# An eight-core hybrid diffusion step: the first norm's work in another order on VectorE and TensorE

**Profiler page.** The page is one execution under the profiler, slowest core; times in us unless marked ns, Lnnn a source line. Parts: engine busy times, 40 slices in busy tenths (PEclk is TensorE's granted clock), DMA queues, the critical chain, the costliest instruction groups (busy, mean ns, idle before and its releaser), DMA issues.

```text
span 1534.1 us, 19100 instructions; the slowest of 8 cores (1526.1 to 1534.1 us)
## 1 busy us (share of the span) xinstructions
PE 1478.2 (96%) x7755; PEld 1271.5 (83%) x7755; DVE 878.3 (57%) x1112; ACT 514.2 (34%) x817; POOL 500.7 (33%) x277
## 2 busy tenths in 40 slices
PE   5899999999999999999999999999998999998998
PEld 4688888888788888888888888888778899898898
DVE  6874335575752534435252443526757777768887
ACT  4211111321430312112121212122346688855554
POOL 0032223122122222222212121212218645635886
PEclk8999999999999999999999999999999999999999
DMA  9442232143031231313132231313212100016775
GB/s 290 157 124 109 83 110 83 69 139 122 14 124 69 83 110 56 123 41 124 42 104 88 83 110 56 123 42 101 63 55 63 49 16 29 29 45 217 244 241 164
DMA packets 45418, 153.09 MB, mean 100 GB/s; under 512 B 5522, under 2 KB 8084, under 8 KB 45332
## 3 DMA queue, kind: packets, MB, share of 16 engines
q1 hardware_dynamic: 45332, 151.88, 29.8%
HBM read 151.10 MB, written 0.75 MB: 99 GB/s over the span
## 4 chain that ended last, share of the span: by engine, by line
PE 81%; DVE 10%; ACT 3%; issue 3%; DMA 2%; POOL 1%; SPq 1%; DVEq 0%; ACTq 0%; POOLq 0%
PE ps L1069 68%; PE ps L1347 3%; DVE up_sq L1976 3%; PE ps L1277 3%; PE ps L1076 2%; PE ps L1366 1%; DVE w_hl L486 1%; DMA shift_rows<-in_mod_rows_dram 1%; PE ps L1325 1%; DMA w_raw<-in_wall_dram 1%; PE ps L1077 1%; PE ps L1300 1%; ACT w_hl L717 1%; POOL w_hl L486 1%; DVE up_sum L1971 1%
## 5 line engine op out<-in xcount | busy, mean ns | idle before, releaser
L1069 PE MATMUL ps<-h,w_hl 128*128 128x512 f32 x3168 | 732.9, 393 | 14.8 <-DVE h L1583 5.0
L1069 PEld LDWEIGHTS ps<-h,w_hl 128*128 128x128 f32 x3168 | 597.2, 189 | 144.3 <-DVE h L1522 9.0
L486 POOL TENSOR_TENSOR w_hl<-w_raw,w_hl 128x1024 fp32r<-128x1024 f32 (+3 forms) x149 | 375.1, 2522 | 952.5 <-ACT w_hl L717 952.3
L1069 PE MATMUL ps<-hid,w_hl 128*128 128x512 f32 x1536 | 350.1, 390 | 0.0
L1069 PEld LDWEIGHTS ps<-hid,w_hl 128*128 128x128 f32 x1536 | 288.3, 188 | 59.6
L717 ACT ACTIVATE w_hl<-w_raw 128x1024 fp32r<-128x1024 f32 (+3 forms) x188 | 189.8, 1019 | 432.8 <-PE ps L1069 310.3
L1474 DVE CUSTOM_DVE_ANT_0 mod_raw<-mod_raw,cond_row 128x1024 f32<-128x1024 f32 x80 | 176.9, 2212 | 67.9 <-ACT tmp L784 66.3
L1545 DVE SCALAR_TENSOR_TENSOR x<-ps,mod,x 128x1024 f32<-128x1024 f32 (+1 forms) x77 | 93.5, 1214 | 186.8 <-PE ps L1069 186.0
L1687 DVE SCALAR_TENSOR_TENSOR tmp<-ps,tmp 128x1024 f32<-128x1024 f32 x32 | 39.2, 1225 | 165.5 <-ACT tmp L824 165.5
L824 ACT ACTIVATE tmp<-ps 128x1024 f32<-128x1024 f32 x32 | 32.9, 1028 | 210.2 <-PE ps L1069 210.2
L1076 PE MATMUL ps<-h_own,w_hl 128*128 128x296 f32 x256 | 66.1, 348 | 6.8 <-POOL w_hl L486 3.9
(11 more groups left out here) (189 smaller groups left out, 1506.2 us busy)
## 6 DMA issues: line engine op xcount, KB each, us to landing
w_raw<-in_wall_dram SPq DMA_DIRECT2D x172, 512.0 KB, 4.6
mod_raw<-in_mod_rows_dram SPq DMA_DIRECT2D x80, 512.0 KB, 4.6
x<-in_x_t_dram SPq DMA_DIRECT2D x8, 512.0 KB, 10.5
scale_rows<-in_mod_rows_dram SPq DMA_DIRECT2D x8, 512.0 KB, 19.4
shift_rows<-in_mod_rows_dram SPq DMA_DIRECT2D x8, 512.0 KB, 19.2
w_raw<-in_wall_dram SPq DMA_DIRECT2D x8, 256.0 KB, 2.6
w_raw<-in_wall_dram SPq DMA_DIRECT2D x4, 384.0 KB, 4.9
mod_raw<-in_wall_dram SPq DMA_DIRECT2D x2, 512.0 KB, 19.6
```

The source lines that it names most:

```text
L486: eng.tensor_tensor(hl_of(b)[:, 1, 0:words], raw_of(b)[0][:, 0:words], hl_of(b)[:, 0, 0:words].bitcast(F32), ALU.subtract).then_inc(w_lo_d ...
L1069: ins = pe.matmul(out[:, half(z)], w[:, a, cols], src[:, b, k, half(z)], start=first and n == 0, stop=last and n == 2)
```

**Old kernel.**

| | before |
|---|---|
| runs shown | 1540.05, 1540.7, 1647.62 us; median 1540.7 us |
| profiled execution | 1535.93 us, span of its slowest core (core 4) 1534.1 us |
| spans of the eight cores | 1526.1 to 1534.1 us, granted TensorE clock 0.984 to 0.993 |
| core 4 over the span | TensorE 96% busy, VectorE 57%, ScalarE 34%, GpSimd 33% |
| first 90 us of core 4 | TensorE 66.65 us busy, granted clock 0.89 |
| from 90 us to the end | TensorE 1411.56 of 1444 us busy, granted clock 0.99 |

**Computes.**

```python
sh1, sc1, g1, sh2, sc2, g2 = jnp.split(jax.nn.silu(cond) @ P['mod_w'][i] + P['mod_b'][i],
                                       MOD_CHUNKS, axis=-1)
h = rmsnorm(x, P['norm1_g'][i]) * (1 + sc1) + sh1
...
bg, cg, xv = jnp.split(h @ w_in, 3, axis=-1)      # w_in is 1024 x 3072
```

**Change tried.** It rewrites the order of three things in this prologue, without changing what is computed.

- **VectorE.** `first_mods(j)` becomes `first_scale(j)` (one row sum, waiting for the scale rows only) and `first_shift(j)` (the other row sum and the two small steps). The reciprocal of the root comes between the two of tile 0. `first_scaled(0)` comes ahead of everything of tile 1, `first_low(0)` ahead of `split_lo` of block 1, `first_low(1)` ahead of block 2, and `first_low(2)` ahead of block 3. From tile 3 on, the scale sum of tile j stands between `first_scaled(j - 1)` and `first_low(j - 1)`.
- **TensorE.** `FIRST_ORDER` gets a third number: part 0 is the four matmuls with the high part of `h`, part 1 the two with its low part. Several units' part 0 come before their part 1. In the last tile the units are finished one after the other.
- **Identity products.** 30, 9 and 20 become 22, 6 and 10.

The numbers of row sums, scaled tiles, low parts, splits, matmuls and loads stay as they were.

```diff
--- before.py
+++ after.py
@@ -54,8 +54,11 @@
 UQ_HEADS = 4
 FIRST_UPS = 3
 FIRST_INS = 4
-FIRST_ORDER = [(0, 0), (1, 0), (0, 1), (1, 1), (0, 2), (1, 2), (2, 0), (2, 1), (2, 2), (0, 3), (1, 3), (2, 3)]
-FIRST_ORDER += [(j, i) for j in range(3, KT) for i in range(FIRST_INS)]
+FIRST_ORDER = [(0, 0, 0), (0, 0, 1), (0, 1, 0), (0, 1, 1)]
+for _tiles, _units in (((1,), (0, 1)), ((0, 1), (2,)), ((2,), (0, 1, 2)), ((0, 1, 2), (3,))):
+    FIRST_ORDER += [(k, i, part) for part in range(2) for k in _tiles for i in _units]
+FIRST_ORDER += [(k, i, part) for k in range(3, KT - 1) for part in range(2) for i in range(FIRST_INS)]
+FIRST_ORDER += [(KT - 1, i, part) for i in range(FIRST_INS) for part in range(2)]
 UQ_CHUNKS, UQ_WORDS = HEADS // UQ_HEADS, UQ_HEADS * QK
 
 
@@ -1060,11 +1063,10 @@
                 lo_ready(pe, b)
                 return hl_of(b)
 
-            def wide(out, w, cols, src, k, first, last, halves=(0, 1), low=None):
-
-                for n, (a, b) in enumerate(TERMS):
-                    if low is not None and b:
-                        pe.wait_ge(h_lo_done, low)
+            def wide(out, w, cols, src, k, first, last, halves=(0, 1), terms=range(3)):
+
+                for n in terms:
+                    a, b = TERMS[n]
                     for z in halves:
                         ins = pe.matmul(out[:, half(z)], w[:, a, cols], src[:, b, k, half(z)],
                                         start=first and n == 0, stop=last and n == 2)
@@ -1157,22 +1159,23 @@
             filled(ins, ("cond",))
             pe.wait_ge(ones_set, 1)
             pe.wait_ge(sq_done, 6)
-            for _ in range(30):
+            for _ in range(22):
                 pe.transpose(unit_ps(("mean", 0))[:, BANK:BANK + P], ident[:, :], ident[:, :])
             mean(("mean", 0), ACC[0])
-            for _ in range(9):
+            for _ in range(6):
                 pe.transpose(unit_ps(("in", 0))[:, 0:P], ident[:, :], ident[:, :])
             spread(("rstd", 0), all_tiles, INVERSE[0])
-            for _ in range(20):
+            for _ in range(10):
                 pe.transpose(unit_ps(("in", 0))[:, 0:P], ident[:, :], ident[:, :])
-            for k, i in FIRST_ORDER:
+            for k, i, part in FIRST_ORDER:
                 name = ("in", i)
-                pe.wait_ge(h_hi_done, k + 1)
-                if k == 0:
+                pe.wait_ge(h_lo_done if part else h_hi_done, k + 1)
+                if k == part == 0:
                     fill(name)
                     weights(i)
-                ins = wide(unit_ps(name), hl_of(i), tile_cols(k), h, k, k == 0, k == KT - 1, low=k + 1)
-                if k == KT - 1:
+                ins = wide(unit_ps(name), hl_of(i), tile_cols(k), h, k, k == 0, k == KT - 1,
+                           terms=(2,) if part else (0, 1))
+                if k == KT - 1 and part:
                     filled(ins, name)
             for s in range(FIRST_INS, BLOCKS_IN):
                 wide_unit(("in", s), s, free=h_free if s == BLOCKS_IN - 1 else None)
@@ -1556,14 +1559,16 @@
                 add_square()
             freed(dve, ("cond",))
 
-            def first_mods(j):
-
-                dve.wait_ge(scale_loaded[j], 16)
-                dve.wait_ge(shift_loaded[j], 16)
-                dve.tensor_tensor_reduce(scale_rows[:, j, :], scale_rows[:, j, :], cond_row[:, :], 1.0, 0.0, ALU.mult, ALU.add,
-                                         mod_acc[:, KT + j:KT + j + 1])
-                after(dve.tensor_tensor_reduce(shift_rows[:, j, :], shift_rows[:, j, :], cond_row[:, :], 1.0, 0.0, ALU.mult,
-                                               ALU.add, mod_acc[:, j:j + 1]))
+            def first_mod_sum(j, rows, loaded, m):
+                dve.wait_ge(loaded[j], 16)
+                return dve.tensor_tensor_reduce(rows[:, j, :], rows[:, j, :], cond_row[:, :], 1.0, 0.0, ALU.mult, ALU.add,
+                                                mod_acc[:, m:m + 1])
+
+            def first_scale(j):
+                first_mod_sum(j, scale_rows, scale_loaded, KT + j)
+
+            def first_shift(j):
+                after(first_mod_sum(j, shift_rows, shift_loaded, j))
                 pair, b0 = slice(j, j + KT + 1, KT), VEC["mod_b"][0]
                 after(dve.tensor_tensor(mod[:, pair], mod_acc[:, pair], vec[:, b0 + j:b0 + j + KT + 1:KT], ALU.add))
                 after(dve.scalar_tensor_tensor(gain[:, 0, j:j + 1], mod[:, KT + j:KT + j + 1], 1.0, col("norm1_g", j),
@@ -1583,25 +1588,29 @@
                 dve.scalar_tensor_tensor(h[:, 1, j, :], tmp[j % 2][:, :], mod[:, j:j + 1], h[:, 0, j, :].bitcast(F32),
                                          ALU.add, ALU.subtract).then_inc(h_lo_done, 1)
 
-            first_mods(0)
+            first_scale(0)
             invert(("mean", 0), root, NT)
-            first_mods(1)
+            first_shift(0)
+            first_scaled(0)
             split_lo(dve, 0)
-            first_scaled(0)
-            first_scaled(1)
+            first_scale(1)
             first_low(0)
             split_lo(dve, 1)
+            first_shift(1)
+            first_scaled(1)
+            first_scale(2)
             first_low(1)
             split_lo(dve, 2)
-            first_mods(2)
+            first_shift(2)
             first_scaled(2)
-            split_lo(dve, 3)
-            for j in range(2, KT):
-                if j + 1 < KT:
-                    first_mods(j + 1)
-                first_low(j)
-                if j + 1 < KT:
-                    first_scaled(j + 1)
+            for j in range(3, KT):
+                first_scale(j)
+                first_low(j - 1)
+                if j == 3:
+                    split_lo(dve, 3)
+                first_shift(j)
+                first_scaled(j)
+            first_low(KT - 1)
             count["t"] = count["h"] = KT
```

**Predicted.** VectorE sets when the front starts, TensorE its length from then on. The front's end 8.8 us earlier, less 1.0 for the clock, gives 7.8 off 1540.7: 1532.9, say 1533 us; range 1527 to 1539.

**Outcome.** The edit hardly moved the run time (-0.38%).

| | before | the change |
|---|---|---|
| median of six runs, all counted | 1540.42 us | 1535.55 us |
| median of the runs compared | 1540.27 us (5 runs) | 1534.74 us (4 runs) |
| ratio, 95% interval | | 0.9962, 0.9949 to 0.9976 |
| profiled execution | 1535.93 us, span 1534.1 | 1533.76 us, span 1531.9 |
| spans of the eight cores | 1526.1 to 1534.1 us | 1522.9 to 1531.9 us |

The change takes 0.38% off, 5.9 us with an interval of 3.7 to 7.9. The forecast was 7.8 us less and 1533 us, range 1527 to 1539. Direction and range held, and the size was 1.9 us too high in the middle. The parts of the sum were further off than that: three of the forecast's own signs inside the front missed, and the clock, which it had seen, cost more and at another place. Some executions, in which one die had a lower clock, are left out of all comparisons of times.

The account below looks back on a forecast made before the run.

Parts of the forecast that it names:

- What bounds the front: Up to unit 4's start at 88.06 us: VectorE sets when the front starts, TensorE how long it lasts from then.
- the marker: Start of unit 3's last six matmuls, 1.36 us before the front's end, which was forecast at 79.3 at full clock.
- The walk through tiles 1 and 2: VectorE and ScalarE steps from scaled product at 26.8 to tile 2's high part at 43.9, low part 45.2 against 49.83.
- The identity products: On TensorE: eight fewer start the sums over partitions 0.74 us earlier; the 3 and 10 fewer bring nothing.
- The clock term: In the front: low clock at tile 1's 12 matmuls costs 1.0 us, between bounds of 0 and 4.9.
- The base: The sum used core 4's timeline: squares summed at 22.21 us, end of the front at 88.06.
- The signs: First unit matmul at 29 to 30, tile 2's low part about 44, no TensorE hole from 44, unit 4 at 79 to 82.
- The sign against the clock step: In the front: a granted clock of 0.50 beyond 43 us would show the clock step wrong.
- the first rival: Clock stays low through the front: price 4.9 us, 3.9 gained, 1536.8 us; chance 0.20.
- The wait for the weight blocks: Rival at block 1's split: loads 2 us later cost 1.6 us, leaving 6.2 gained, 1534.5 us; chance 0.10.
- The gain was carried to the end: After 88 us the rest shifts equally; rival, gain lost later or order ineffective, 1540.7 us, chance 0.05.
- The clock did not stay low beyond the front: Rival from 43.9 us on: low clock through all 156 matmuls, 29 us slower, 1570 us; chance 0.03.

Follow-up runs that it names:

- again: After the change: the changed kernel rerun, ratio to before 0.9937, median 1532.6 us. After 30/6/10: that kernel rerun, ratio 0.9936, median 1531.4 us.
- 30/6/10: The changed kernel with 30 instead of 22 identity products ahead of the sums, 6 and 10 behind as in the change; time ratio to before 0.9918.

**Why the prediction was right or wrong.**

**What bounds the front: right.** VectorE's order sets when TensorE may run without a hole, and TensorE the length from there. From tile 2's high part to the marker it takes 34.18 us on the cores of the change (47.61 to 81.80 on core 2, 45.19 to 79.37 on core 3); the forecast had 150 x 0.227 = 34.0. The run with VectorE's order alone confirms who carries the gain. One sentence ahead of the prediction goes too far, though: the first 57 us do not hold almost all of TensorE's idle time. On core 4 it idles 23.35 us there and 32.5 us from 90 us on; what is true is that the change can reach only the first.

**The walk through tiles 1 and 2: right.** Scaled product to tile 2's high part: 17.1 forecast (26.8 to 43.9), 17.08 on core 2 and 17.09 on core 3. VectorE's new cycle: 5.36 forecast, and (70.24 - 59.51) / 2 = 5.37 between two low parts of core 2.

**The identity products: this step failed.** The forecast put the fewer products at "nothing, as long as the clock does not answer". It does answer. The forecast's own numbers held the warning: 22 products end 1.5 us before 23.16, at 21.7, and the sums start at 22.26. That is a gap of 0.6 us, and it is missing from the list of new holes (1.5, 1.4, 0.6, 2.7, 0.3 and 1.3 us are those behind the spread). The two profiles of the change show 1.0 us in the mean of the cores. The gain from earlier sums was put too high as well: 0.74 us on core 4, but in the mean of the cores the sums had started 0.30 us behind the squares, so there was 0.25 us to win.

**The clock term: too small and at the wrong place.** I took 1.0 us, placed at tile 1's twelve matmuls, with the slow sums and spread only in the upper bound. The runs show the reverse. Behind tile 2 nothing is lost on the clock, and at tile 1 nothing either, since the 17.1 us are VectorE's and cover TensorE's slower pieces. But the way from the squares to the scaled product was longer (means of the cores, us):

| step | forecast | the change | again | 30/6/10 | again |
|---|---|---|---|---|---|
| squares to the start of the sums | 0.05 | 0.05 | 0.06 | 0.48 | 0.32 |
| sums | 1.84 | 2.37 | 2.28 | 1.90 | 1.91 |
| root and reciprocal, to the spread | 0.60 | 0.89 | 0.96 | 0.60 | 0.60 |
| spread | 2.05 | 3.08 | 3.03 | 2.05 | 2.05 |
| to the scaled product | 0.05 | 0.13 | 0.13 | 0.13 | 0.12 |
| together | 4.59 | 6.52 | 6.46 | 5.15 | 5.00 |

Of the 1.9 us that the change is over the forecast, 1.8 sit in the three steps that are at their forecast length with 30 products: this is what the clock cost. 30 products win back only 1.4 of it, because they hold up the sums by 0.3 to 0.4 us.

**The base: one core for eight.** The sum was made on core 4, the slowest before, with squares summed at 22.21 and its marker at 86.69. The means of the cores are 22.57 and 86.07. That made the forecast's start 0.4 us too early and the old end 0.6 us too late. In the two profiles of the change the squares were summed at 23.51 and 22.90. Nothing of the change lies ahead of the squares, and over the fourteen profiles of all kernels they are summed between 22.14 and 23.51; so this reads as scatter of the loads between executions, but it is not shown that it is.

Together for the marker: forecast 79.3 + 1.0 - 1.36 = 78.9, measured 81.31. The squares are 1.30 late, the way to the scaled product 1.93 longer, the last stretch 0.1 to 0.2 longer, and the 1.0 at tile 1 did not come. That is the difference of 2.4. As the old end was taken 0.6 too late, the marker moved by 4.8 where the forecast had 7.8; the time moved by 5.9, and its interval, 3.7 to 7.9, holds both.

**The signs.** In the mean of the eight cores the first unit matmul came at 32.6 us (forecast 29 to 30), tile 2's low part at 47.2 (about 44), unit 4 at 82.7 (79 to 82): all three missed by the late start. There was no hole behind tile 2's high part, as forecast. The sign against the clock step, 0.50 beyond 43 us, came up on five cores of the change (1, 2, 5, 6 and 7 were at 0.50 from 43 to 44), without a price, as VectorE was behind anyway and the clock was back before the last 156 matmuls. That the time still fell inside the range is due in part to the range's width, 12 us, which had room for the first rival.

**The rivals.** The first one, a low clock in the front, came true on most cores, with less than its price of 4.9: its early part cost 1.8 us where 1.4 was put, and its late part happened on five cores and cost nothing. The wait for the weight blocks did not show: the high split of block 1 ran without waiting on the cores read, because everything ahead of it came later than worked out. The gain was carried to the end: the marker moved by 4.8 and 5.4 us, the mean of the cores' spans from 1531.8 to 1527.7, 4.1 us. The clock did not stay low beyond the front.

**What stays open.** What makes the clock fall at the spread: the gap and the number of products both count, but one core loses the clock behind 0.44 us (core 1 of the change, spread 3.16) and another keeps it behind 0.65 (core 3, 2.05), and with 30 products one keeps it behind 1.49. A run with a fixed gap and a varied number, at one release, would be needed. Nor is how much of the squares' lateness is chance, since each kernel has one or two profiles.

**What to carry to other kernels.**

When a chain of small steps is shortened, look at what kept TensorE's clock up while it was waiting: filler work that looks useless may pay for the next latency-bound step. Here it had to reach up to the step, and more of it made a short gap less harmful; too much of it, or too late, held up the step itself. Write down every gap that the new order leaves, also the one ahead of the step that you made earlier. Work with several cores' rows when the step in question is a microsecond: core 4's start and end were both off by half of one. Where an engine waits on a round trip through others, move work into that wait whose data have landed; it costs nothing until the data are the last to come.

**What was not expected of the hardware.**

- With 22 products, gaps of 0.3 to 1.8 us ahead of the sums went with a slow spread on 20 of 21 cores (the change: 3.03 and 3.08 us in the mean); without a gap it was slow on 1 of 11. With 30 products gaps of 0.3 to 1.5 us went with it on 5 of 17.
- GpSimd's subtraction of 128x1024 did not overlap with VectorE's row sums, nor even with its 128x2 additions: 2.19 us in place of 0.16, 3.37 in place of 1.22. In the other direction, too, GpSimd waits: 3.34 us on core 4 in place of 2.50.
- On one of the chips all these kernels ran about 1% longer, with the matmuls behind tile 2 taking 36 us where others take 34.2. The granted clock there is a third value beside 0.50 and 1.00: 0.81 from 50 to 60 us (30/6/10, cores 0 to 5). Both profiles of the change, on other chips, have 1.00 there on all cores.
